# A decoder block with routed experts: moving the bias rows and the extra items' products into the second item, and writing out the first pair

**Profile.** One profiled execution on the slowest core, in us unless ns is written; L12 is line 12 of the kernel. 1 busy time (PEld: TensorE's weight loads), 2 busy tenths in 40 slices (PEclk: granted clock), 3 DMA queues, 4 the chain that ended last, 5 costly groups with the idle time before them and its releaser, 6 DMA issues.

```text
span 1424.3 us, 27529 instructions
## 1 busy us (share of the span) xinstructions
PE 1365.6 (96%) x11227; PEld 646.5 (45%) x11227; DVE 747.1 (52%) x1485; ACT 224.2 (16%) x417; POOL 190.5 (13%) x242
## 2 busy tenths in 40 slices
PE   6999999999999999999999999999999999999998
PEld 5888887778953333333232323323232232323233
DVE  5213736765257475454646445464654456465544
ACT  5224436642220000000000000000000000000000
POOL 2001400000002112021111202011120202112020
PEclk9999999999999999999999999999999999999999
DMA  6232320003689999999999999999999999999994
GB/s 193 90 117 70 108 89 1 2 31 119 250 305 371 411 399 421 405 410 413 411 416 399 416 410 412 412 408 415 400 420 404 411 417 410 412 408 412 394 407 164
DMA packets 59704, 447.28 MB, mean 314 GB/s; under 512 B 8656, under 2 KB 26096, under 8 KB 35056
## 3 DMA queue, kind: packets, MB, share of 16 engines
q1 hardware_dynamic: 56528, 436.22, 76.8%
q0 software_dynamic: 3072, 10.49, 2.3%
q10 hardware_dynamic: 64, 0.02, 0.0%
HBM read 442.51 MB, written 4.19 MB: 314 GB/s over the span
## 4 chain that ended last, share of the span: by engine, by line
PE 74%; DMA 19%; issue 4%; DVE 1%; ACT 1%; POOL 0%; SPq 0%; DVEq 0%; POOLq 0%; ACTq 0%
PE ps L1886 31%; DMA gu_head<-in_w_gate_up_dram 11%; PE ps L1921 9%; DMA gu_tail<-in_w_gate_up_dram 7%; PE ps L1852 7%; PE ps L1522 3%; PE ps L1523 3%; PE ps L1524 3%; PE ps L1929 2%; PE ps L1546 2%; PE ps L1544 2%; PE ps L1545 2%; PE ps L1513 1%; PE ps L1515 1%; PE ps L1514 1%
## 5 line engine op out<-in xcount | busy, mean ns | idle before, releaser
L1886 PE MATMUL ps<-gu_head,xT 128*32 128x512 f32 x2304 | 257.2, 594 | 2.5 <-DMA gu_head<-in_w_gate_up_dram 2.5
L1346 DVE TENSOR_TENSOR x_tok<-x_tok,ps 128x1024 f32<-128x1024 f32 x64 | 77.9, 1220 | 249.5 <-PE ps L1852 249.5
L1886 PE MATMUL ps<-gu_head,xT_odd 128*32 128x512 f32 x1536 | 168.8, 592 | 0.8 <-DVE act_gu L1310 0.6
L917 ACT ACTIVATE act_s<-act_gu 128x768 f32<-128x768 f32 (+1 forms) x32 | 23.6, 738 | 922.3 <-DVE act_gu L1321 922.3
L1886 PEld LDWEIGHTS ps<-gu_head,xT 128*32 128x32 f32 x2304 | 70.7, 110 | 169.0 <-issue 158.5
L1310 DVE STREAM_TRANSPOSE act_gu<-ps 128x512 f32<-128x512 f32 x80 | 57.2, 715 | 140.9 <-PE ps L1886 136.0
L694 POOL DMA_INDIRECT xg<-h_dram,idx_g x32 | 70.0, 2187 | 439.0 <-DVE row_all L1279 439.0
L1921 PE MATMUL ps<-dn_even,aT 128*32 128x512 f32 x1024 | 116.1, 594 | 0.0
L957 DVE TENSOR_TENSOR st_l<-st_w,st_h 128x2048 fp32r<-128x2048 f32 x25 | 57.3, 2292 | 110.0 <-ACT st_h L758 110.0
L1921 PE MATMUL ps<-dn_odd,aT 128*32 128x512 f32 x960 | 106.1, 594 | 0.0
L1886 PEld LDWEIGHTS ps<-gu_head,xT_odd 128*32 128x32 f32 x1536 | 49.3, 110 | 116.5 <-issue 111.3
(11 more groups left out here) (396 smaller groups left out, 2023.4 us busy)
## 6 DMA issues: line engine op xcount, KB each, us to landing
gu_head<-in_w_gate_up_dram SPq DMA_DIRECT2D x96, 2048.0 KB, 23.8
gu_tail<-in_w_gate_up_dram SPq DMA_DIRECT2D x32, 2048.0 KB, 20.7
dn_even<-in_w_down_dram SPq DMA_DIRECT2D x32, 2048.0 KB, 25.0
dn_odd<-in_w_down_dram SPq DMA_DIRECT2D x32, 2048.0 KB, 21.5
st_w<-in_w_in_dram SPq DMA_DIRECT2D x17, 1024.0 KB, 5.3
st_w<-in_w_out_dram SPq DMA_DIRECT2D x4, 1024.0 KB, 5.1
x_tok<-in_x_dram SPq DMA_DIRECT2D x4, 512.0 KB, 5.2
st_w<-in_w_o_swa_dram SPq DMA_DIRECT2D x4, 512.0 KB, 3.5
```

The costliest lines, as they stand in the source:

```text
L1346: v.tensor_tensor(x_tok[:, c, :].rearrange("p (h n) -> p h n", h=2), x_tok[:, c, :].rearrange("p (h n) -> p h n", h=2), ps[:, banks, :], A ...
L1886: ins = pe.matmul(ps[j * GROUP:(j + 1) * GROUP, n, :], rows_of(i)[:, k, n * GROUP:(n + 1) * GROUP], gu_columns(k, j), start=(k == 0), stop ...
```

**Starting point.**

| what | value |
|---|---|
| time, median of 3 runs | 1428.14 us (1426.05 to 1429.81) |
| the profiled execution's own time | 1426.08 us |
| its span | 1424.3 us |
| TensorE busy (PE) | 1365.6 us, 96% |
| VectorE busy (DVE) | 747.1 us, 52% |
| weights and activations moved | 447.28 MB, mean 314 GB/s |

**Computes.**

```python
h2 = rms_norm(x, norm2_g)
return x + moe_ffn(h2, ...)

def moe_ffn(h, w_router, b_router, w_gate_up, b_gate_up, w_down, b_down):
    logits = (t @ w_router).astype(jnp.float32) + b_router.astype(jnp.float32)
    top_val, top_idx = lax.top_k(logits, TOP_K)
    gate = jax.nn.softmax(top_val, axis=-1)
    ...
    def expert_block(args):
        xb, e = args
        gu = xb @ w_gate_up[e] + b_gate_up[e]          # 1024 x 2048 weights
        g, u = gu[:, :D_FF_EXPERT], gu[:, D_FF_EXPERT:]
        g = jnp.minimum(g, SWIGLU_LIMIT)
        u = jnp.clip(u, -SWIGLU_LIMIT, SWIGLU_LIMIT)
        a = (u + 1.0) * (g * jax.nn.sigmoid(SWIGLU_ALPHA * g))
        return a @ w_down[e] + b_down[e]               # 1024 x 1024 weights
```

**Patch.** TensorE sends the first item's rows in two parts, `gate_up(0)` starts on the first, and the six warming products in front of it go. The two `bias_rows` and `extras` leave `gate_up(0)`: `extras` and `bias_rows(0)` come behind step 5 of the second item, `bias_rows(1)` behind it. The first pair is written out on TensorE and SyncE, so that neither waits for the number of pairs before it. On VectorE the work for item 2 and the first activation move ahead of the extra items' tables and the first `add_bias`.

```diff
--- before.py
+++ after.py
@@ -413,6 +413,7 @@
         row_copied, turn = sem("row_copied"), sem("turn")
         sel_wide = sem("sel_wide")
         x_raw, token_ready = sem("x_raw"), sem("token_ready")
+        rows_half, xT_first = sem("rows_half"), sem("xT_first")
 
         def groups(i):
             return N_GROUPS - i % 2
@@ -586,17 +587,23 @@
             for q in range(KD // 2):
                 gu_free(q, 1)
                 load_gu(e1, q)
+
+            def load_item(e, i, pair):
+
+                for q in range(KD // 2):
+                    gu_free(q, i, pair)
+                    load_gu(e, q)
+                for j in (0, 1):
+                    sp.wait_ge(dn_used[j], counted(2, i - 1, pair))
+                    load_dn(e, i, j)
+
+            for i in (2, 3):
+                load_item(sp.value_load(experts[0:1, i:i + 1], min_val=0, max_val=E - 1), i, 0)
             sp.wait_ge(items_ready, 1)
             n_pairs = sp.value_load(pairs[0:1, 0:1], min_val=PAIRS, max_val=MAX_PAIRS)
-            with sp.Fori(0, n_pairs) as pair:
+            with sp.Fori(1, n_pairs) as pair:
                 for i in (2, 3):
-                    e = sp.value_load(experts[0:1, bass.ds(pair * 2 + i, 1)], min_val=0, max_val=E - 1)
-                    for q in range(KD // 2):
-                        gu_free(q, i, pair)
-                        load_gu(e, q)
-                    for j in (0, 1):
-                        sp.wait_ge(dn_used[j], counted(2, i - 1, pair))
-                        load_dn(e, i, j)
+                    load_item(sp.value_load(experts[0:1, bass.ds(pair * 2 + i, 1)], min_val=0, max_val=E - 1), i, pair)
             for h in (0, 1):
                 for c in range(NB):
                     sp.wait_ge(sums_added, n_pairs * 4 + (h * NB + c + 6))
@@ -1280,8 +1287,9 @@
 
             def move_first_rows():
 
+                dve.wait_ge(rows_half, 1)
+                v.tensor_tensor(xT[:, 0:5, :], xT_a, bc(g2_near[:, 0:5], 2, SLOTS), ALU.mult).then_inc(xT_first, 1)
                 dve.wait_ge(x_raw, 1)
-                v.tensor_tensor(xT[:, 0:5, :], xT_a, bc(g2_near[:, 0:5], 2, SLOTS), ALU.mult)
                 v.tensor_tensor(xT[:, 5:KD, :], xT_b, bc(g2_near[:, 5:KD], 2, SLOTS), ALU.mult).then_inc(xT_ready, 1)
 
             def turn_rows(i, pair=None):
@@ -1410,7 +1418,13 @@
             v.tensor_scalar(x_expert[:, :], x_expert[:, :], E - 1.0, None, ALU.min).then_inc(extra_ready, 1)
             index(1)
             keep_gates(1)
-            add_bias(0)
+            e = dve.value_load(experts[0:1, 2:3], min_val=0, max_val=E - 1)
+            pick(2, e)
+            turn_rows(1)
+            turn_out(0)
+            index(2)
+            keep_gates(2)
+            activate(0, 0)
             dve.wait_ge(extra_ps_done, 1)
             v.memset(experts[:, 2 * E:ITEMS], 0)
             v.tensor_copy(experts[:, E:2 * E], extra_ps[0:1, 0, :])
@@ -1421,13 +1435,7 @@
             then(v.tensor_reduce(pairs_f[:, :], past[:, :], AX.X, ALU.add))
             v.tensor_scalar(pairs[:, :], pairs_f[:, :], float(PAIRS), None, ALU.add).then_inc(items_ready, 1)
             dve.wait_ge(items_ready, 1)
-            e = dve.value_load(experts[0:1, 2:3], min_val=0, max_val=E - 1)
-            pick(2, e)
-            turn_rows(1)
-            turn_out(0)
-            index(2)
-            keep_gates(2)
-            activate(0, 0)
+            add_bias(0)
             add_bias(1)
             dve.wait_ge(bdn_out, 8)
             dve.sem_inc(y_kept, 1)
@@ -1873,12 +1881,17 @@
                     pe.matmul(ps[:, BIAS_BANKS[c], :], gateT[c * E:(c + 1) * E, :], b_dn[h][c * E:(c + 1) * E, :],
                               start=True, stop=True).then_inc(bdn_ps, 1)
 
-            def gate_up(i, pair=None, last=False):
-
-                pe.wait_ge(xT_ready, counted(2, i + 1, pair))
+            def gate_up(i, pair=None, first=False, last=False):
+
+                if i == 0:
+                    pe.wait_ge(xT_first, 1)
+                else:
+                    pe.wait_ge(xT_ready, counted(2, i + 1, pair))
                 if i > 0:
                     pe.wait_ge(gu_out, counted(2, i, pair))
                 for k in range(KD):
+                    if i == 0 and k == 5:
+                        pe.wait_ge(xT_ready, 1)
                     if k % 2 == 0:
                         pe.wait_ge(gu_in[k // 2], counted(32, i * 16 + 16, pair))
                     for n in range(groups(i)):
@@ -1895,15 +1908,14 @@
                         down(0, pair)
                     if i == 0 and k == 1:
                         lists(1)
-                    if i == 0 and k in (2, 5):
-                        bias_rows(k // 4)
-                    if i == 0 and k == 3:
+                    if first and k == 5:
                         extras()
+                        bias_rows(0)
 
             def extras():
 
                 pe.wait_ge(extra_ready, 1)
-                pe.wait_ge(gates_step, 3)
+                pe.wait_ge(gates_step, 5)
                 for a, col in enumerate((x_expert, x_first, x_low)):
                     ins = pe.matmul(extra_ps[:, a, :], col[:, :].broadcast_to([E, P]), eyes[0:E, :], start=True, stop=True)
                 ins.then_inc(extra_ps_done, 1)
@@ -1943,19 +1955,26 @@
             pe.matmul(big_ps, big_col[:, :].broadcast_to([E, P]), eyes[0:E, :], start=True, stop=True).then_inc(order_ps, 1)
             pe.wait_ge(gates_ready, 1)
             pe.transpose(ps[:, 5, 0:P], r_gt[:, :, :].rearrange("p c e -> p (c e)"), ident[:, :]).then_inc(gateT_ps, 1)
-            first_rows(range(1, KD)).then_inc(x_raw, 1)
+            first_rows(range(1, 5)).then_inc(rows_half, 1)
+            first_rows(range(5, KD)).then_inc(x_raw, 1)
             pe.wait_ge(rows0_ready, 1)
             pe.wait_ge(idx_ready, 1)
             for a in (0, 1):
                 for c in range(NB):
                     ins = pe.matmul(list_v[:, a, 2:5], sel[:, c, a, :], row_tab[:, c, 0, 2:5], start=(c == 0), stop=(c == NB - 1))
             ins.then_inc(gates0_ps, 1)
-            keep_warm(6)
             gate_up(0)
             lists(2)
+            gate_up(1, 0, first=True)
+            bias_rows(1)
+            lists(3, 0)
+            down(0, 0)
+            gate_up(2, 0)
+            lists(4, 0)
+            down(1, 0)
             pe.wait_ge(items_ready, 1)
             n_pairs = pe.value_load(pairs[0:1, 0:1], min_val=PAIRS, max_val=MAX_PAIRS)
-            with pe.Fori(0, n_pairs) as pair:
+            with pe.Fori(1, n_pairs) as pair:
                 for i in (1, 2):
                     gate_up(i, pair)
                     lists(i + 2, pair)
```

**Outcome.** Slower: a run takes 0.71% more time than it did.

The kernel after the change takes 1437.38 us, the median of six runs (1435.15 to 1439.43), against 1427.81 us for the kernel before in six runs. The ratio is 1.0071 with a 95% interval of 1.0056 to 1.0085: it is slower, by 8 to 12 us.

A forecast was written before the change was run, and what follows sets the result against it. The prediction took the stream of expert-weight loads as the bound; loads about 4 us early, half useless, against TensorE 4.4 us late with the stream lagging 3 to 4.4 us, summed to +3.4 us, about 1431.5 us, range 1426 to 1437 us.

The forecast's parts named there:

- expert weights bound this stretch: Behind the first items, weight slices run at 400 to 420 GB/s and TensorE waits for loads.
- the second item's products would start at 440.4 us: Second item on TensorE: products start at 440.4 us instead of 444.7, its loads about 4 us earlier.
- half of the 4 us by which the loads come early is useless: Second item's loads: half of their early gain is lost, since later loads wait for frees 4.4 us late.
- 4.2 us off the first item's path: First item on TensorE: warming products 1.3 us, bias products 1.07 + 1.07 and extras' 0.78 us removed.
- TensorE's lag behind the wait: Before the fourth item: TensorE resumes at 463.0 us instead of 458.6, 4.4 us late.
- a wait of 5.6 us: After the second bias products, ending at 457.4 us: TensorE stands still 5.6 us for VectorE's add, registers and choice.
- the step from there to the time: After TensorE's late restart: with an empty backlog of loads, the stream lags by 3 to 4.4 us.
- the two overlap by 0.7 us: End of the second item: VectorE's addition starts about 456.7 us, while the second bias products run to 457.4.
- the forecast named this at 1 to 2 us: Behind TensorE's long idle: the clock could halve for some microseconds, 1 to 2 us more.
- the sum: Whole kernel: +3.4 us, about 1431.5 us.
- Its strongest way to the other side: At TensorE's wait: registers fetched while waiting, adds overlap products, stall under 1 us, 4 us kept: 1425 us; no separate chance.

**Why the prediction was wrong in size and right in direction.**

The forecast was about 1431.5 us, 3.4 us over the kernel before, with a range of 1426 to 1437 us; measured were 1437.38 us, 9.6 us over it. Main cause, by the runs: the second bias products were put behind the second item, and with them VectorE's addition (2.5 us), register fetch and loop entry (2.5 us) and choice of the fourth item's rows (1.3 us) came onto TensorE's path. TensorE idled for 6.33 us, in place of no wait at all. With the bias products and additions alone put back into the first item the time fell from 1437.38 to 1430.88 us and the wait to 2.0 us. With the extra items' products put back too it was 1428.09 us, the time of before.

Point by point:

- The forecast said that expert weights bound this stretch and that only the frees of their buffers count. This held. From 460 to 520 us the loads ran at 405 GB/s before and at 341 after, 3.8 MB less, which at 410 GB/s are 9.4 us. The load at the end of the third item, which waits for TensorE, was issued 9.05 us late, and the profiled execution ended 10.8 us later.
- It said that the second item's products would start at 440.4 us and that half of the 4 us by which the loads come early is useless. The products started at 442.60 us. The last load of the second item was issued 2.97 us earlier (440.98 instead of 443.95 us) but took 12.2 instead of 8.9 us to land, so it landed no earlier. From 411 to 460 us the mean rate was 353 instead of 340 GB/s, 0.64 MB or 1.6 us of lead, which the next 60 us lost several times over.
- It took 4.2 us off the first item's path. The trace shows 1.32 + 3.37 = 4.69 us, because the gate and up products, now interrupted less often, also took 20.88 instead of 21.33 us.
- It put TensorE's lag behind the wait at 4.4 us, out of a wait of 5.6 us, and the step from there to the time at 3 to 4.4 us. The lag by which TensorE issued the load at the end of the third item was 9.05 us. Here is the step that failed: the mechanism was right, and the lag was mis-sized, in four terms. First, the wait was 6.33 us, because the addition began only when the last bias product had ended; the forecast let the two overlap by 0.7 us, although in the kernel before, too, the addition began 1.1 us after the first bias product (428.63 against 427.54 us), as the last one ended. Second, the clock halved in the wait, and the products behind it took 1.74 us longer; the forecast named this at 1 to 2 us and left it out of the sum. Third, the second item began 0.93 us later against the first item's end than before. Its gathered rows landed at 436.37 us, 1.0 us later than before, while TensorE was 3 us earlier with the first item, and VectorE turned them and took the first item's result only then. Fourth, the first rows ran partly at half clock (0.50 from 412 to 414 us) and took 1.53 us longer; the forecast has no term for it. With the 0.15 us ahead of all this and the 0.5 us saved beyond the forecast these make up the 4.65 us between 4.4 and 9.05, to within 0.1 us.
- The fourth of these terms can't be put down to the change: everything ahead of 411 us is the same in both kernels. Of eight profiled executions four had the half clock at about 400 to 405 us, and four, the one after the change among them, at about 410 to 417 us, where it falls on the first rows (8.10 instead of 6.57 us). Two kernels that are alike up to 460 us, the one with the bias products put back and the one with idle products added to it, lie on either side. So it isn't the code of this stretch alone that decides it; what does stays open, and so does how often it fell on the first rows in the other executions.
- The lag was also passed on more fully than the sum has it, which took 3.4 of 4.4 us. In the profiled executions the load four pairs later was 8.6 us late and the last one 10.4 us, and the medians of the kernels are 9.6 us apart.
- Its strongest way to the other side was that VectorE's registers would be fetched while it waits. They weren't: the 2.54 us followed the addition in the kernel after just as they had in the kernel before.

The Trainium skill, in "TensorE: Matmul & The Clock Gate", section "HAM oscillation — how this bites in real kernels", says that a wait between bursts of products puts the clock back, so that the next burst starts slow. The trace agrees: the clock was 1.00 when the wait of 6.33 us began (460 to 462 us) and 0.50 from 464 to 469 us, which is the lower of its two levels, 1.2 GHz; it was 1.00 again from 470 us; with TensorE given idle products in that wait it stayed at 1.00.

The halved clock behind the wait was tried by keeping TensorE at work in it with idle products. The first 32 products behind it took 3.60 instead of 5.31 us, and the kernel 1433.21 us: 6 us over the kernel before remain by the ratio, so the wait itself is the larger part. That the place matters was tried with 7.79 us of idle products, added to the kernel with the bias products back. In the first pair the median rose from 1430.88 to 1435.65 us and the loads fell to 220 and 203 GB/s; two pairs later it was 1430.90 us, and the loads kept 382 to 426 GB/s. The intervals of these ratios overlap, so the size is loose: 4.8 us of 7.8 by the medians, 7.2 between the two profiled executions. Which of the two is nearer stays open.

Also open are the 3 us (interval -0.1 to 4.7) that remained with the bias products alone put back, where TensorE's load at the end of the third item was issued only 0.7 us later than before. Whether the late products of the extra items cost time of their own isn't settled either: with them alone put back the kernel took 1434.96 us, 2.4 us less than after the whole change, with intervals that just touch, and the wait stayed at 6.4 us.

**What to carry to other kernels.**

Before taking work out of a busy engine's path, follow the answer it needs: a product whose result another engine must add, before that engine can give the next go-ahead, costs its round trip and not its length, so it belongs early, where other products hide the trip. In a stream of loads look for the place where a load lands soonest after its issue: here 8.9 us at the end of the third item, 18.8 us two pairs later. At the first place a late engine was paid for to the end, for the larger part at least; at the second the queue hid 7.8 us. If TensorE stands still for 6 us as here, count the slow clock behind it too, 1.7 us. And a single profiled execution of this kernel can differ from another by several us far behind the change, so read a difference at the place where it arises.

**What the runs showed of the hardware that wasn't expected.**

- Fetching registers and entering a loop took VectorE 2.54 us between two instructions, in the kernel before and after the change, and 2.53 to 2.57 us in the six kernels of the experiments. Where the instruction ahead was the awaited addition, all of it came on top.
- An indirect gather of 64 rows of 4 KB, issued at 427.98 us amid weight loads, kept its reader on VectorE waiting until 436.37 us, 8.4 us after its issue; in the kernel before, issued at 426.85 us, it took 8.5 us. The second item couldn't begin before these rows had landed and been turned.

```profile
436.37 3.58 DVE L1306 STREAM_TRANSPOSE xT_odd<-xg 32x256 f32<-32x256 f32 x8 [6.50 <-DMA xg<-h_dram,idx_g]
```

- A 2 MB load in the first item took 8.4 to 9.8 us to land, although loads in a full queue follow one another about every 5 us (2.1 MB at 410 GB/s). Issued 6.4 us apart, from 425 to 445 us, such loads moved 295 to 383 GB/s before the change, against 410 behind. Issued 3 us earlier after the change, the last of them took 12.2 us.
- From the load near 745 us to the last load the eight profiled executions took 629.0 to 633.7 us, although they run the same code there. What sets this spread isn't known.
